# The first gate tile of a merge is computed inside the tail of a recurrence

## The edit

On PE, the two gate sums of output tile 0 leave the merge's loop and get a function of their own, `merge_first_gate`. It computes one of them with 8 F32 products from `w0` and `hT` as they are, without cutting. Gate sum 0 is placed in the recurrence's tail, between the turning of half 0 and the turning of half 1; gate sum 1 stands at the head of `merge_tensor`. PE no longer waits for the end of the stage `rwkv`; instead the second projection waits for "ob", 1. ACT and DVE cut the weights of tile 1 where they used to cut those of tile 0, and cut none in the iteration of tile 1. The sigmoid of the first gate waits for both gate sums, since it overwrites `hT`, which the second still reads. The loans of `w1` and `w2` now end with "rw yo", 7, 1 in place of the end of the stage, which lets SP issue the next loads then. Gates 0 in `w0` are freed by the two new sums and by the cut of tile 1.

```diff
-        return self.end(self.lent[key]) if key in self.lent else self.free[key]
+        return [self.at(*self.lent[key])] if key in self.lent else self.free[key]
...
             b.append(t)
+        if q:
+            merge_first_gate(pe, K, 0)
         pe.wait_ge(at("rw y scaled", q))
...
-    C.order = [("gate", f, j) for f in range(KD) for j in range(2)] + [("out",) + job for job in product_jobs(KD)]
+    C.order = [("gate", f, j) for f in range(1, KD) for j in range(2)] + [("out",) + job for job in product_jobs(KD)]
...
+def merge_first_gate(pe, K, j):
+
+    gv = K.place["weights", "merge gates", 0][:, :].rearrange("p (j k n) -> p j k n", j=2, k=KD)
+    b, before = K.take("banks", "merge", "gate", 0, j)
+    pe.wait_ge(before, K.at("weights", "merge gates", 0))
+    sums(pe, b[:, :], lambda k: gv[:, j, k, 0:P], lambda k: K.hT[:, k, :], KD).then_inc(
+        *K.done(K.merge.S.pe, "merge", "cut used", ("gate", 0, j), frees=[("weights", "merge gates", 0)]))
+
+
 def merge_tensor(pe, K):
     M, at, done = K.merge, K.at, K.done
+    merge_first_gate(pe, K, 1)
     for f in range(KD):
...
-            pe.wait_ge(before)
+            pe.wait_ge(before, at("ob", 1) if j else None)
...
-        for j in range(2):
+        for j in range(2 if f else 0):
             cols = cut_views(M.C, ("gate", f, j))
...
+def merge_cuts(cut, e, K, f):
+
+    for j in range(2 if f != 1 else 0):
+        cut(e, K, K.merge.C, ("gate", max(f, 1), j))
+
+
 def merge_scalar(act, K):
     M, at, done = K.merge, K.at, K.done
     for f in range(KD):
-        for j in range(2):
-            cut_scalar(act, K, M.C, ("gate", f, j))
+        merge_cuts(cut_scalar, act, K, f)
...
-            act.wait_ge(at("merge", "cut used", ("gate", f, j)),
+            act.wait_ge(at("merge", "cut used", ("gate", f, j if f else 1)),
...
-        for j in range(2):
-            cut_vector(dve, K, M.C, ("gate", f, j))
+        merge_cuts(cut_vector, dve, K, f)
...
-    K.lent = {("lent", n): K.rwkv.S for n in range(2)}
+    K.lent = {("lent", n): ("rw yo", RN - 1, 1) for n in range(2)}
...
     rwkv_tensor(pe, K)
-    pe.wait_ge(K.end(K.rwkv.S))
     merge_tensor(pe, K)
```

## The computation

```python
h = rmsnorm(x, attn_norm_g[l])
proj = h @ w_in[l]                       # gate_a and gate_b are two 1024-wide slices of it
o_a, o_b = nsa_mixer(...), rwkv7_mixer(...)
merged = jax.nn.sigmoid(gate_a) * (o_a @ w_proj_a[l]) + jax.nn.sigmoid(gate_b) * (o_b @ w_proj_b[l])
x = x + (merged @ w_out[l])
```

## Baseline

| | us |
|---|---|
| median of 3 runs (1905.25 to 1911.42) | 1908.19 |
| the profiled execution, its own time | 1910.67 |
| its span, first to last instruction | 1908.9 |
| PE busy in the span | 1693.3 (89%) |
| last product of the recurrence to the first of the merge, on PE | about 520.3 to 547.4 |
| the merge on PE, first to last product | about 547.4 to 736 |

### One profiled run, no edit

One profiled execution on the slowest core, in us unless ns is written; L12 is line 12 of the kernel. 1 busy time (PEld: TensorE's weight loads), 2 busy tenths in 40 slices (PEclk: granted clock), 3 DMA queues, 4 the chain that ended last, 5 costly groups with the idle time before them and its releaser, 6 DMA issues. The chain is left out here.

```text
span 1908.9 us, 24622 instructions
## 1 busy us (share of the span) xinstructions
PE 1693.3 (89%) x10187; PEld 1064.7 (56%) x10187; DVE 756.6 (40%) x1512; ACT 548.0 (29%) x962; POOL 80.7 (4%) x97
## 2 busy tenths in 40 slices
PE   6988999869869996999999979899998947999994
PEld 3644556459836675888888863343743723333331
DVE  2124344662532334554554542393434343222223
ACT  2242234432321223442442421541433111111110
POOL 0000000100000000010110100000000001000001
PEclk9987999979979997999999999899999968999997
DMA  5720310000023341314222042101030085999984
GB/s 173 199 66 12 90 65 1 28 18 4 4 89 110 111 133 57 118 59 133 88 79 88 33 133 82 56 2 44 22 112 0 0 323 211 349 398 395 378 343 174
DMA packets 124856, 228.10 MB, mean 119 GB/s; under 512 B 25197, under 2 KB 75895, under 8 KB 120649
## 3 DMA queue, kind: packets, MB, share of 16 engines
q1 hardware_dynamic: 113520, 202.62, 30.2%
q0 software_dynamic: 5728, 12.63, 1.9%
q10 hardware_dynamic: 5496, 11.27, 1.6%
HBM read 267.36 MB, written 21.01 MB: 151 GB/s over the span
## 5 line engine op out<-in xcount | busy, mean ns | idle before, releaser
L379 PE MATMUL bank<-hT,w 128*128 128x512 f32 (+3 forms) x416 | 187.1, 607 | 10.5 <-DVE dsa_tmp L492 7.5
L384 PE MATMUL bank<-h_hi,cut 128*128 128x512 f32 x480 | 192.6, 401 | 1.6 <-DVE cut L1802 1.6
L385 PE MATMUL bank<-h_lo,cut 128*128 128x512 f32 x480 | 189.0, 394 | 0.0
L386 PE MATMUL bank<-h_hi,cut 128*128 128x512 f32 x480 | 189.0, 394 | 0.0
L379 PEld LDWEIGHTS bank<-hT,w 128*128 128x128 f32 (+3 forms) x416 | 75.4, 184 | 116.5 <-issue 109.1
L1802 DVE TENSOR_TENSOR cut<-w,cut 128x1024 fp32r<-128x1024 f32 x98 | 115.4, 1221 | 30.3 <-ACT cut L1795 30.3
L1795 ACT ACTIVATE cut<-w 128x1024 fp32r<-128x1024 f32 x98 | 98.5, 1047 | 91.6 <-PE bank L386 82.5
L1185 PE MATMUL bank<-hT,w 128*128 128x512 f32 x224 | 105.9, 612 | 7.2 <-ACT x_res L1200 6.9
L384 PEld LDWEIGHTS bank<-h_hi,cut 128*128 128x128 f32 x480 | 90.3, 188 | 24.9 <-DVE cut L1802 2.1
L385 PEld LDWEIGHTS bank<-h_lo,cut 128*128 128x128 f32 x480 | 90.3, 188 | 23.0 <-issue 1.9
L386 PEld LDWEIGHTS bank<-h_hi,cut 128*128 128x128 f32 x480 | 90.2, 188 | 21.3
(11 more groups left out here) (501 smaller groups left out, 2655.0 us busy)
## 6 DMA issues: line engine op xcount, KB each, us to landing
wd<-in_w_exp_down SPq DMA_DIRECT2D x48, 1024.0 KB
w<-in_w_exp_gate SPq DMA_DIRECT2D x48, 512.0 KB, 9.6
w<-in_w_exp_up SPq DMA_DIRECT2D x48, 512.0 KB, 11.2
w<-in_w_up SPq DMA_DIRECT2D x22, 1024.0 KB, 7.6
w<-in_w_in SPq DMA_DIRECT2D x6, 2048.0 KB, 8.0
slot_out<-n_h ACTq DMA_DIRECT2D x24, 512.0 KB
w<-in_w_in SPq DMA_DIRECT2D x9, 1024.0 KB, 8.5
w<-in_w_out SPq DMA_DIRECT2D x4, 2048.0 KB, 8.1
```

The costliest lines, as they stand in the source:

```text
L379: i = pe.matmul(out, lhs(k), rhs(k), start=(k == 0), stop=(k == n - 1))
L384: pe.matmul(out, lhsT[0], rhs[0], start=start, stop=False)
L385: pe.matmul(out, lhsT[0], rhs[1], start=False, stop=False)
L386: return pe.matmul(out, lhsT[1], rhs[0], start=False, stop=stop)
```

## On the chip

Change in run time: -1.0%.

| | before | after |
|---|---|---|
| median, us | 1908.31 | 1888.70 (1887.33 to 1889.77, 4 runs) |
| ratio | | 0.9897, 95% interval 0.9879 to 0.9915 |
| profiled execution / its span, us | 1910.67 / 1908.9 | 1889.70 / 1887.9 |
| D: first turning's start to tile 2's first projection, us | 64.87 | 43.51 |

The change gains 19.6 us by the medians, 21.0 by the two profiled executions. D lost 21.36 us.

The account below looks back on a forecast made before the run. It took PE alone to bound the merge behind a 13.14 us load wait. Terms 13.14, 5.45, 1.60 and 2.64 less 1.41 gave 21.42, with seams 21.46; against the median of 1908.19 this made 1886.7 us, range 1882 to 1895.

Parts of the forecast that it names:

- What bounds: In the merge: PE alone bounds from 547.38 on; before that its first projection waits 13.1 us for late-issued weights.
- The early load: SP issues the projections' weights at about 520.4, they land at 528.8, and the 13.14 us wait goes.
- Gate sum 0: Between the two turnings: the F32 sum takes 6.86 us, fits with 0.85 to spare, and takes 5.45 off the path.
- rival (a): Between the turnings: gate sum 0 runs at the low clock and delays the second turning; 1888.4 to 1894.3 us, chance 0.08.
- Second turning: Turning of half 1 on PE: at full clock it takes 2.08 us instead of 3.68, a gain of 1.60.
- Tile 2: In the merge on PE: output tile 2 starts at 564.12 against 585.58, 21.46 us earlier.
- The cutting: ACT and DVE have the operands of tile 1's gate sums ready 7.5 us ahead of PE, so cutting costs nothing.
- The time: Whole kernel: 1889.2 us for the profiled execution, 1886.7 against the median of 1908.19, 1.1% less.
- Slow start as a term of its own: PE's low clock before the change: 1.60 us at the second turning and 2.64 at the first two projections.
- Rival (b): Ahead of the first projection: weights still land late, so the early load is worth nothing; 1900 us, chance 0.04.
- rival (c): Further into the merge: PE falls to clock 0.50 in the denser stretch; slower, 1922 us with 35 us, chance 0.03.
- the F32 sum: Gate sum 1 at the merge's head: making it in F32 instead of cut costs 1.41 us.

Follow-up runs that it names:

- second comparison: The unmodified changed kernel measured again beside the kernel before: 1887.49 us against 1909.35, ratio 0.9880.
- late loans: The changed kernel, but the lent weight buffers come back at the end of the recurrence stage as before: 1895.39 us, ratio 0.9926.
- the run with a cut sum: The changed kernel, but gate sum 1 uses cut operands and stands behind the four projections of tiles 0 and 1: 1891.41 us, ratio 0.9913.
- the loans alone: The kernel before with only the early return of the lent weight buffers: 1901.28 us, ratio 0.9957.
- the hole alone: The kernel before with only gate sum 0 in F32 placed between the two turnings: 1903.50 us, ratio 0.9972.
- unread work in the hole: The kernel before with 8 F32 products into a bank nobody reads, ahead of the second turning: 1909.57 us, ratio 1.0003.

## Afterwards

### Why the prediction was right

- **What bounds.** PE without a gap behind the load, and the load bound by SP's wait: right. Undoing the loans cost 8.65 us, and from tile 2 on nothing changed (160.21 us in both).
- **The early load.** Forecast at 0.3 us ahead of the first turning, issued 0.38 ahead. PE has no wait for a DMA in the merge.
- **Gate sum 0.** Forecast 6.86 us and 0.85 us to spare; 16 instructions in the hole, and 0.71 us to spare. Gate sum 1, which has the same form, takes 6.97 (533.57 to 540.54). That is 0.11 above the term, the largest miss among the sizes in the sum. The clock was at 1.00, so rival (a) fell. By the Trainium skill ("FP8 and Floating Point Precision", TensorE Precision Notes) true FP32 takes four passes through the array, from which the prediction's estimate was 7.25 us; the measured 6.97 lies nearer the row of F32 projections.
- **Second turning.** Forecast 2.08 us, measured 2.01 from its start to the next sum.
- **Tile 2.** Forecast 43.41 us behind the first turning, measured 43.51. The cutting was ready at 541.78 + 4.90 = 546.68, 7.2 us ahead of PE (forecast 7.5).
- **The time.** Forecast 1886.7 with 1882 to 1895; measured 1888.7. The 2 us between don't come from D. For the profiled execution the forecast was 1889.2, and it took 1889.70: the first turning started 0.99 us later and the stages behind took 0.6 less. The other 1.5 us arise because the forecast took off 2.48 us, by which the profiled execution before stood above its median, and the one after stands only 1.00 above its own. In the second comparison the gain was 0.4 us above the forecast instead of 1.9 below, so how near the time came is in part chance; D is not.
- **Slow start as a term of its own.** The prediction put 4.24 us of the gain on the clock; keeping PE busy with unread products gave 4.22.

Rival (b), a load that still comes late, and rival (c), a lower clock in the denser stretch, show nowhere in the trace after. The price of rival (b) was wrong, though: it counted a gain of 8.2 us (1900) if the loans don't end early, and the run with late loans gained 12.71 in D. It had taken the wait as unchanged at 13.14, but gate sum 1 runs inside it and leaves 5.82; against that, the pair is slow again (9.55 us), which it had not counted.

What the prediction didn't price is that gate sum 1 also covers the wait for `obT`: it counted the F32 sum as a price of 1.41 us alone. Its own numbers held this, since without the sum the second projection would come at 542.93 - 6.86 = 536.07, 1.15 us ahead of `obT` at 537.22; the run with a cut sum showed that wait, 1.01 us.

### What to carry to other kernels

A wait in front of the bounding engine costs more than its length when the engine's clock falls in it: here 2.6 us beside a wait of 13.1, and 1.6 beside a hole of 7.8. Work that needs none of the awaited results pays for itself in such a hole even in a dearer form, but only as far as the hole reaches, and then its next instruction is on the path. Let a lent buffer return with its last reader, not with the end of the stage, and look at what stands behind each removed instruction before pricing it: it may have been covering another wait.

### What the runs showed of the hardware

The price of a cold start isn't fixed. The first pair of projections, 6.87 us at the clock 1.00, took 8.63, 8.92, 9.42, 9.50 and 9.55 us in five kernels in which the same products stood behind an idle stretch in which the clock had fallen to 0.50 (the loans alone, the hole alone, unread work in the hole, the kernel before, late loans). Both forecasts that took 9.5 for it (the loans alone, the hole alone) came out 0.6 to 0.9 us too high by that term. No run shows what decides which it is.
